# Layer-norm sums on ScalarE and part of the expert combination on TensorE, in a two-layer decoder trunk

## The chip, the cores and the metric

The kernel runs on one NeuronCore of a Trainium2 chip. The metric is the device time of one execution, in microseconds. The core has TensorE (PE) for products, VectorE (DVE), ScalarE (ACT) and GpSimd (POOL), a DMA system with 16 engines, and SyncE (SP), which issues most transfers.

## The reference, cut to what matters

512 tokens of width 1024 pass through two layers, first one with stick-breaking attention, then one with a causal convolution; both also attend to 256 memory tokens. Each layer ends so:

```
y = concatenate([mix, mem_out], -1) @ w_o
x = layer_norm(ALPHA * x + y, ln_g[0], ln_b[0])     # "residual" below
f = moe_ffn(x, router_w, router_bias, w_in, w_out)  # best 2 of 16 experts
x = layer_norm(ALPHA * x + f, ln_g[1], ln_b[1])     # "combination" below
```

where f of a token is g0 * (row of its first expert) + g1 * (row of its second), and the layer norm subtracts the mean over the 1024 features, divides by the root of the variance plus 1e-5, multiplies by ln_g and adds ln_b.

## The kernel before

The program is written by hand for each engine: each has its own list of instructions, and the lists meet only through semaphores. So the order on an engine is the order in its list, and a wait holds up everything behind it on that engine. Tokens lie in `xrow`, four tiles (t = 0 to 3) of 128 tokens by 1024 features.

Products of float32 accuracy are made from split halves: ACT rounds a piece (xh, wh), DVE takes the rest (xl, wl), PE multiplies three times (L1389 to L1391). The plain float32 products that concern us (`ident`, `ones`) are issued as two records each.

**Residual.** The output projection makes tiles 0 and 1 in a first sweep over the weights and tiles 2 and 3 in a second, in PSUM banks 4 to 7. For tiles 2 and 3 DVE does in turn `add(t)` (L989), `norm_head` (two `bn_stats`, `bn_aggr`, plus epsilon; L951 to L959), `norm_mid` (L961 to L970: subtract the mean and multiply by ln_g, L965; wait for GpSimd's reciprocal root, L492; multiply by it and add ln_b, L969). Each finished row tile (`row_ready`) is transposed by PE (L1351), copied to `xT` half by ACT (L563) and half by DVE (L815, behind both norms in DVE's list), and goes to the router (L1538).

**Experts.** Sixteen experts run in a loop that handles 128 tokens each; the two that follow one another use alternate buffers. Their output rows go to DRAM (L675, L679).

**Combination.** When the last expert's rows are in DRAM, GpSimd issues eight indirect gathers (L549), two for each tile, j = 2t + k. `combine` (L1208 to L1219) handles the tiles in order on DVE: two multiply-adds (L1213) with the gate as the scalar, then `norm_head` and `norm_mid`. After layer 0 each finished tile is transposed by PE into a pair of PSUM banks (two pairs in turn), rounded by ACT (`x_high`, L589), and DVE takes the rest (`x_low`, L822), which frees the pair for the tile after next. After layer 1 each tile is stored (L437). The stage ends the program.

Of the kernel before, what the change touches and what calls it, by code (L numbers as in the profile page):

```python
# [53 lines left out]
TABLES = E // PER_TABLE  # L54
FAR_DVE = 5 * (ROUNDS - 1) * E + 1
# [38 lines left out]
def build(nc, x, mem, router_w, router_bias,  # L94
# [12 lines left out]
    with ExitStack() as ctx:  # L107
# [82 lines left out]
        def part(start, *shape):  # L190
# [25 lines left out]
        hTh, hTl = (m[:, :, :].rearrange("p i (k n) -> p i k n", k=FK) for m in (mem_h, mem_l))  # L216
        placed = mqT[:, 0, 0:(TT + 1) * E]
# [50 lines left out]
            sem(n) for n in ("mu_mm", "mu_v", "yc_v", "sq_a", "var_mm", "var_v", "lnv_a", "rsb_v", "z_v", "mix_a"))  # L268
        out_done = sem("out_done")
# [61 lines left out]
        def expert_rows(w, e, c):  # L331

            view = w.rearrange("e (c k p) n -> c e p k n", k=PIECE, p=P)[c]
            if isinstance(e, int):
                return view[e]
            return view[bass.ds(e, 1)].rearrange("e p k n -> p (e k) n")

# [104 lines left out]
        def _(pool):  # L442
# [52 lines left out]
            for layer in range(2):  # L495
                if layer == 1:
                    pool.wait_ge(yg_v, 2 * TT)
# [58 lines left out]
        def _(act):  # L556
# [28 lines left out]
            def x_high(layer):  # L585
                for t in range(TT):
# [69 lines left out]
            def moe(layer):  # L656
# [79 lines left out]
            for layer in range(2):  # L736
# [66 lines left out]
                moe(layer)  # L803
                if layer == 0:
                    x_high(1)
# [3 lines left out]
        def _(dve):  # L809
# [161 lines left out]

            def mix_low(layer, i):
# [9 lines left out]
            def residual(layer):  # L982
# [95 lines left out]
            def slots_and_gates(layer):  # L1078
# [30 lines left out]
                step(v_.tensor_tensor(near_gate[:, :, :], near_gate[:, :, :], gate[:, :, :], ALU.mult))  # L1109
# [98 lines left out]
            def combine(layer):  # L1208
                i = 2 * layer + 1
                for t in range(TT):  # L1210
                    for k in range(2):
# [3 lines left out]
                        dve.wait_ge(yg_v, 2 * t + k + 1 + layer * 2 * TT)  # L1215
                    norm_head(i, t)
                    norm_mid(i, t)
                    if layer == 0 and t >= 2:
                        x_low(1, t - 2)  # L1219
# [117 lines left out]
        def _(pe):  # L1337
# [391 lines left out]

            for layer in range(2):  # L1730
# [6 lines left out]
                moe(layer)  # L1737
                if layer == 0:
                    for t in range(TT):
                        x_transpose(2, t)  # L1740
# [25 lines left out]
```

## Time and profile before

| | |
|---|---|
| Median of three runs | 1492.48 us (1488.99 to 1496.05) |
| The profiled execution | 1485.81 us, span 1484.1 us |
| Residual of tiles 2 and 3, layer 0, from the last products to the first router product of tile 2 | 381.3 to 394.0 us |
| Combination of layer 0, from the first gather to the last tile's transposes | 749.2 to 786.8 us |
| Combination of layer 1, from the first gather to the end | 1446.9 to 1484.1 us |

Times in the profile count from the start of the span. A row of the timeline gives the start, the duration, the engine, the line, what is written and read, and in brackets how long the engine had been idle and what released it. The rows of neighbours on one engine overlap by up to 0.1 us.

### The profile page before, as it was taken

Reading aid. Unit: us, or ns where it says so; the run is one execution under the profiler, and the core shown is the slowest. Engines: PE = TensorE matmul, PEld = TensorE weight load, DVE = VectorE, ACT = ScalarE, POOL = GpSimd, SP = SyncE. Lnnn points to the kernel's source line nnn. Section 1 sums busy time; section 2 is a strip of 40 time slices with the busy share of each in tenths; the row PEclk is TensorE's granted clock in tenths of the full one; section 3 lists DMA queues with packets and bytes.
Section 4 is the critical chain, followed back from the end, with each engine's and each line's share of the span. In section 5 each row is a group of like instructions: output and inputs, shape, how many; then the busy total and the mean of one; then the engine's idle time right before and its main releaser. Section 6 shows DMA issues by size and latency. Waiting matters only on the chain.

```text
span 1484.1 us, 16247 instructions
## 1 busy us (share of the span) xinstructions
PE 1255.8 (85%) x5769; PEld 998.2 (67%) x5769; DVE 992.3 (67%) x1036; ACT 744.1 (50%) x889; POOL 107.7 (7%) x153
## 2 busy tenths in 40 slices
PE   4999999788657999999917999999856799999980
PEld 4878778456546788888715787766644688888860
DVE  2133342566477888888754878776656788888857
ACT  2113332343235677777513767547322577777750
POOL 0001101000010000000030000000011000000003
PEclk8999999999668999999957999999966899999995
DMA  9321111000657899999940210100066699999944
GB/s 312 116 85 58 57 57 57 29 0 0 226 185 269 322 412 397 412 395 404 345 147 29 86 53 33 56 31 0 1 227 250 223 358 412 400 403 404 388 162 170
DMA packets 98943, 295.68 MB, mean 199 GB/s; under 512 B 6948, under 2 KB 33572, under 8 KB 98886
## 3 DMA queue, kind: packets, MB, share of 16 engines
q1 hardware_dynamic: 87366, 252.96, 45.6%
q0 software_dynamic: 6912, 25.17, 4.5%
q10 hardware_dynamic: 4608, 16.78, 2.8%
q8 instruction: 37, 0.61, 0.2%
q14 instruction: 20, 0.16, 0.0%
HBM read 271.82 MB, written 23.07 MB: 199 GB/s over the span
## 4 chain that ended last, share of the span: by engine, by line
PE 69%; DVE 14%; ACT 6%; issue 3%; POOL 2%; DMA 2%; SPq 1%; ACTq 1%; POOLq 0%; DVEq 0%
PE ps L1389 20%; PE ps L1391 19%; PE ps L1390 19%; DVE wl L1130 3%; ACT wh L687 3%; PE ps L1570 2%; PE ps L1444 2%; ACT arena L675 2%; DVE wl L980 1%; POOL arena L549 1%; DVE stats L955 1%; PE ps L1384 1%; PE ps L1467 1%; POOL rstd L492 1%; PE ps L1456 1%
## 5 line engine op out<-in xcount | busy, mean ns | idle before, releaser
L1130 DVE TENSOR_TENSOR xl<-ring,xh 128x2048 fp32r<-128x2048 f32 x128 | 292.5, 2285 | 29.1 <-ACT xh L687 28.8
L687 ACT CAST xh<-ring 128x2048 fp32r<-128x2048 f32 x128 | 244.0, 1908 | 43.4 <-PE ps L1391 42.2
L1130 DVE TENSOR_TENSOR wl<-ring,wh 128x2048 fp32r<-128x2048 f32 x64 | 146.6, 2291 | 59.6 <-ACT wh L687 58.0
L1389 PE MATMUL ps<-xh,xgTh 128*128 128x512 f32 x376 | 155.2, 413 | 25.9 <-DVE xl L1130 15.6
L687 ACT CAST wh<-ring 128x2048 fp32r<-128x2048 f32 x64 | 122.3, 1911 | 64.6 <-PE ps L1391 47.4
L1390 PE MATMUL ps<-xh,xgTl 128*128 128x512 f32 x376 | 151.3, 402 | 0.0
L1391 PE MATMUL ps<-xl,xgTh 128*128 128x512 f32 x376 | 151.2, 402 | 0.0
L1389 PE MATMUL ps<-xh,wh 128*128 128x512 f32 x288 | 116.3, 404 | 3.5 <-DVE wl L827 3.4
L1391 PE MATMUL ps<-xl,wh 128*128 128x512 f32 x288 | 113.1, 393 | 0.0
L1390 PE MATMUL ps<-xh,wl 128*128 128x512 f32 x288 | 113.0, 393 | 0.0
L597 ACT CAST wh<-ring 128x1024 fp32r<-128x1024 f32 x44 | 45.6, 1047 | 128.0 <-PE ps L1391 113.6
L1389 PE MATMUL ps<-wh,xh 128*128 128x256 f32 (+1 forms) x256 | 91.0, 355 | 21.1 <-DVE wl L980 15.8
L1389 PEld LDWEIGHTS ps<-xh,xgTh 128*128 128x128 f32 x376 | 73.4, 195 | 41.8 <-issue 27.1
L1391 PE MATMUL ps<-wl,xh 128*128 128x256 f32 (+1 forms) x256 | 88.2, 344 | 0.0
L1390 PE MATMUL ps<-wh,xl 128*128 128x256 f32 (+1 forms) x256 | 88.0, 344 | 0.0
L1391 PEld LDWEIGHTS ps<-xl,xgTh 128*128 128x128 f32 x376 | 73.5, 195 | 16.5
L1390 PEld LDWEIGHTS ps<-xh,xgTl 128*128 128x128 f32 x376 | 73.7, 196 | 14.6
L504 POOL DMA_INDIRECT arena<-rows,slot_tok x32 | 41.6, 1300 | 525.8 <-PE ps L1570 479.4
L827 DVE TENSOR_TENSOR wl<-ring,wh 128x1024 fp32r<-128x1024 f32 x44 | 53.1, 1221 | 31.7 <-ACT wh L597 31.7
L1389 PEld LDWEIGHTS ps<-wh,xh 128*128 128x128 f32 x256 | 50.0, 196 | 35.3 <-issue 30.4
L1351 PE MATMUL ps<-ident,xrow 128*128 128x128 f32 x128 | 26.5, 382 | 48.8 <-DVE xrow L969 26.9
L1389 PEld LDWEIGHTS ps<-xh,wh 128*128 128x128 f32 x288 | 54.6, 190 | 18.9 <-issue 7.3
(224 smaller groups left out, 2593.2 us busy)
## 6 DMA issues: line engine op xcount, KB each, us to landing
ring<-in_l_moe_w_in SPq DMA_DIRECT2D x128, 1024.0 KB, 7.4
ring<-in_l_moe_w_out SPq DMA_DIRECT2D x64, 1024.0 KB, 7.6
ring<-in_l_w_in SPq DMA_DIRECT2D x22, 1024.0 KB, 5.2
near<-arena ACTq DMA_DIRECT2D x32, 512.0 KB, 6.6
ring<-in_l_w_o SPq DMA_DIRECT2D x10, 1024.0 KB, 4.7
ring<-in_l_mem_wkv SPq DMA_DIRECT2D x4, 1024.0 KB, 12.4
rows<-xrow SPq DMA_DIRECT2D x8, 512.0 KB, 11.1
xrow<-in_x SPq DMA_DIRECT2D x4, 512.0 KB, 5.1
```

The lines of the kernel that those rows point to most:

```text
L504: g.indirect_dma_start(out=xg[0:CAP, par, :], in_=rows_dram[layer], out_offset=None, in_offset=bass.IndirectOffsetOnAxis(ap=slot_tok[0:CAP ...
L597: a.copy(wh[:, :, u % 2, :], unit_raw(u)).then_inc(wh_a, 1)
L675: a.copy(yo[:, par, :], ps[:, 4:6, :].rearrange("p b n -> p (b n)")).then_inc(y_a, 1)
L687: a.copy(wq_h[q % 3], ring[:, slot_of(n), :]).then_inc(wq_a, 1)
L827: v_.tensor_tensor(wl[:, :, u % 2, :], unit_raw(u), wh[:, :, u % 2, :].bitcast(F32), ALU.subtract).then_inc(wl_v, 1)
L1130: v_.tensor_tensor(wq_l[q % 3], ring[:, slot_of(n), :], wq_h[q % 3].bitcast(F32), ALU.subtract).then_inc(chunks_used, 1)
L1351: ins = t_.transpose(ps[:, first + (t % 2) * 2 + b, k * P:(k + 1) * P], xrow[:, t, (4 * b + k) * P:(4 * b + k + 1) * P], ident[:, :])
L1389: t_.matmul(dst, hi, moving_hi, start=first, stop=False)
L1390: t_.matmul(dst, lo, moving_hi, start=False, stop=False)
L1391: return t_.matmul(dst, hi, moving_lo, start=False, stop=last)
L1444: ins = t_.matmul(ps[:, 2 + kb, at:at + n], (neg_tri if other == kb else neg_one)[:, :], soft[:, o:o + n], start=False, stop=True, skip_gr ...
L1570: ins = t_.transpose(ps[:, 6 + k // 4, (k % 4) * P:(k % 4) * P + CAP], xg[0:CAP, par, k * P:(k + 1) * P], ident[0:CAP, 0:CAP])
```

## The change

Three parts.

1. For tiles 2 and 3 of each residual and for all four tiles of each combination, the sums for the norm come from ACT: a Copy scaled by -1/1024 with an accumulated sum gives the negative mean, then a Square of (x - mean) with an accumulated sum gives 1024 times the variance. DVE divides and adds epsilon, and does the two passes that apply the norm.
2. In the combination PE makes ALPHA * x + g0 * y0 + g1 * y1 for tiles 1 and 2 (layer 0) or 1, 2 and 3 (layer 1): two products of 512 columns with the identity and four with diagonal matrices that hold the gates, in PSUM. Tile 0 (and 3 in layer 0) stays on DVE. ACT makes the diagonals, four or six copies of 128x128, behind the second expert's step.
3. The order of DVE, ACT and PE in the combination is written anew; in the residual both adds come first.

```diff
+PE_ROWS = ((1, 2), (1, 2, 3))
+            def row_stats(i, t, rows, scratch):
+                if i:
+                    act.wait_ge(var_a, i)
+                a.activation(scratch, rows, ACT.Copy, scale=-1.0 / D, accum_out=mv[:, t, 0:1]).then_inc(mean_a, 1)
+                act.wait_ge(mean_a, i + 1)
+                a.activation(scratch, rows, ACT.Square, bias=mv[:, t, 0:1], accum_out=mv[:, t, 1:2]).then_inc(var_a, 1)
+            def added_stats(layer, t):          # ACT
+                if t in PE_ROWS[layer]:
+                    act.wait_ge(sum_mm, added_by_pe(layer, t))
+                else:
+                    act.wait_ge(yg_v, by_dve(layer, t))
+                row_stats(layer * 6 + 2 + t, t, added(layer, t), wh_f[:, 0:D])
...
+                act.wait_ge(gates_v, layer + 1)  # ACT, behind step(1, 1) of the experts
+                for n, t in enumerate(PE_ROWS[layer]):
+                    for kk in range(2):
+                        a.activation(gate_turn[2 * n + kk], ident[:, :], ACT.Copy, scale=near_gate[:, kk, t:t + 1]).then_inc(turn_a, 1)
...
+                residual_stats(layer, 2)         # ACT, behind the last wo_high
+                residual_stats(layer, 3)
                 xT_half(layer, 2)
                 xT_half(layer, 3)
...
+                for t in range(TT):              # ACT, behind the experts
+                    if layer == 0 and t == TT - 1:
+                        x_high(1, (0,))
+                    added_stats(layer, t)
                 if layer == 0:
-                    x_high(1)
+                    x_high(1, (1, 2, 3))
...
-                for t in range(2, TT):           # DVE, residual
-                    add(t)
-                    norm_head(2 * layer, t)
-                    norm_mid(2 * layer, t)
+                add(2)
+                add(3)
+                for t in (2, 3):
+                    norm_variance(layer * 6 + t - 2, t)
+                    norm_scaled(t, xrow[:, t, :])
+                norm_last(2 * layer, 2)
+                norm_last(2 * layer, 3)
...
+                add_outputs(0)                   # DVE, combination
+                scaled(0)
+                scaled(1)
+                norm_last(i, 0)
+                if layer == 0:
+                    add_outputs(3)
+                scaled(2)
+                norm_last(i, 1)
+                if layer == 0:
+                    x_low(1, 0)
+                scaled(3)
+                norm_last(i, 2)
+                norm_last(i, 3)
+                if layer == 0:
+                    x_low(1, 1)
...
+            def add_outputs(layer):              # PE
+                pe.wait_ge(x_final, layer + 1)
+                pe.wait_ge(y_a, E + layer * E)
+                for n, t in enumerate(PE_ROWS[layer]):
+                    pe.wait_ge(turn_a, 2 * (len(PE_ROWS[0]) * layer + n) + 2)
+                    for half in range(2):
+                        cols = slice(half * 512, half * 512 + 512)
+                        t_.matmul(ps[:, 2 * n + half, :], ident[:, :], xrow[:, t, cols], start=True, stop=False)
+                    for k in range(2):
+                        pe.wait_ge(yg_in[2 * t + k], 16 * (layer + 1))
+                        for half in range(2):
+                            cols = slice(half * 512, half * 512 + 512)
+                            ins = t_.matmul(ps[:, 2 * n + half, :], gate_turn[2 * n + k], yg[:, 2 * t + k, cols], start=False, stop=(k == 1))
+                    ins.then_inc(sum_mm, 1)
```

`scaled(t)` is `norm_variance` (a 128x1 operation that waits for `var_a`) and `norm_scaled` (one pass, reading PSUM where PE made the tile); `norm_last(t)` is the pass of L969 with its wait for GpSimd. In layer 1 GpSimd's clearing of three pads waits for DVE's and PE's sums of layer 0.

## Rows read from the trace of the kernel before

**Rows 1.** The page: span, and busy time of PE, DVE and ACT
```profile
span 1484.1 us, 16247 instructions
PE 1255.8 (85%) x5769; PEld 998.2 (67%) x5769; DVE 992.3 (67%) x1036; ACT 744.1 (50%) x889; POOL 107.7 (7%) x153
```
**Rows 2.** Stretches: width, busy PE, PEld, DVE, ACT, POOL, then granted clock, DMA share, GB/s
```profile
742.00:753.00 11.00, 0.06 (x1) 0.00 (x0) 0.00 (x0) 2.29 (x2) 2.88 (x4) 0.66 0.49 167
753.00:786.00 33.00, 5.88 (x24) 4.71 (x24) 28.25 (x36) 3.51 (x6) 11.98 (x12) 0.50 0.31 110
1451.00:1484.00 33.00, 0.00 (x0) 0.00 (x0) 26.57 (x32) 0.00 (x0) 10.47 (x9) 0.50 0.45 170
```
**Rows 3.** Timeline of the residual, layer 0, tiles 2 and 3
```profile
381.31 1.37 DVE L989 SCALAR_TENSOR_TENSOR xrow<-xrow,ps 128x512 f32<-128x512 f32 x2 [2.71 <-PE ps L1391]
382.72 1.29 DVE L955 BATCH_NORM_STATS2 stats<-xrow 128x6 f32<-128x512 f32 x2
...
384.51 1.52 POOL L492 TENSOR_TENSOR rstd<-mv,minus_half 128x1 f32<-128x1 f32 x1 [24.73 <-DVE mv L959]
...
387.41 1.97 PE L1351 MATMUL ps<-ident,xrow 128*128 128x128 f32 x8 [0.61 <-DVE xrow L969]
...
391.93 1.28 DVE L969 SCALAR_TENSOR_TENSOR xrow<-xrow,rstd,lnp 128x1024 f32<-128x1024 f32 x1 [0.44 <-POOL rstd L492]
393.14 0.68 DVE L815 COPY arena<-ps 128x512 f32<-128x512 f32 x1
```
**Rows 4.** Timeline of the combination, layer 0
```profile
751.68 0.94 POOL L549 DMA_INDIRECT arena<-near,near_i  x1 [0.30 <-issue]
...
755.74 1.28 DVE L1213 SCALAR_TENSOR_TENSOR xrow<-arena,near_gate,xrow 128x1024 f32<-128x1024 f32 x1 [0.88 <-DMA arena<-near,near_i]
...
758.69 1.27 DVE L965 SCALAR_TENSOR_TENSOR xrow<-xrow,mv,lnp 128x1024 f32<-128x1024 f32 x1
759.37 1.40 POOL L549 DMA_INDIRECT arena<-near,near_i  x1 [0.30 <-issue]
...
786.80 1.94 PE L1351 MATMUL ps<-ident,xrow 128*128 128x128 f32 x8 [6.44 <-DVE xl L822]
```
**Rows 5.** Timeline of the combination, layer 1
```profile
1449.37 0.94 POOL L549 DMA_INDIRECT arena<-near,near_i  x1 [0.30 <-issue]
...
1479.75 1.28 DVE L969 SCALAR_TENSOR_TENSOR xrow<-xrow,rstd,lnp 128x1024 f32<-128x1024 f32 x1 [0.44 <-POOL rstd L492]
```
**Rows 6.** The eight gathers of layer 0: from issue to landing
```profile
DMA to landing us min/median/max: 4.3/5.9/6.2
```
**Rows 7.** Groups of ACT instructions by line and shape
```profile
L597 ACT CAST wh<-ring 128x1024 fp32r<-128x1024 f32 x44 | 45.6, 1047 | 128.0 <-PE ps L1391 113.6 <-DMA ring<-in_l_w_in 14.5
L675 ACT COPY arena<-ps 128x1024 f32<-128x1024 f32 x32 | 32.5, 1016 | 43.5 <-PE ps L1391 43.5
L633 ACT ACTIVATE probs<-ps,mstat 128x256 f32<-128x256 f32 x32 | 14.7, 472 | 24.1 <-DVE mstat L898 24.1
L633 ACT ACTIVATION_READ_ACCUMULATOR probs<-ps,mstat 128x1 f32 x32 | 6.5, 203 | 0.0
L628 ACT ACTIVATE arena<-ps 128x256 f32<-128x256 f32 x8 | 3.1, 385 | 1.1 <-PE ps L1444 1.1
```
**Rows 8.** Timeline of PE: plain float32 products, then the start of the convolution layer
```profile
991.76 7.03 PE L1723 MATMUL ps<-mixT,ones 128*128 128x512 f32 x16
...
792.69 0.63 PE L1390 MATMUL ps<-xh,wl 128*128 128x512 f32 x1
...
796.87 0.39 PE L1391 MATMUL ps<-xl,wh 128*128 128x512 f32 x1
```
**Rows 9.** Timeline of ACT: diagonals of the convolution; then the fourth expert of layer 0
```profile
809.36 0.39 ACT L748 ACTIVATE diag_l<-ident,lt 128x128 fp32r<-128x128 f32 x1
809.65 0.39 ACT L747 ACTIVATE diag_h<-ident,convc 128x128 fp32r<-128x128 f32 x1
...
508.06 0.60 ACT L665 ACTIVATE arena<-ps 128x512 f32<-128x512 f32 x1 [0.81 <-PE ps L1391]
```

More of the change, by code:

```diff
@@ L216, in build @@
         hTh, hTl = (m[:, :, :].rearrange("p i (k n) -> p i k n", k=FK) for m in (mem_h, mem_l))
+        gate_turn = [kTm[:, 0, :, :].rearrange("p a m -> p (a m)")[:, i * P:(i + 1) * P] for i in range(4)]
+        gate_turn += [vm[:, 0, :, :].rearrange("p a m -> p (a m)")[:, i * P:(i + 1) * P] for i in range(2)]
         placed = mqT[:, 0, 0:(TT + 1) * E]
@@ L336, in expert_rows, with added_by_pe, added, by_dve @@
             return view[bass.ds(e, 1)].rearrange("e p k n -> p (e k) n")
+        def added_by_pe(layer, t):
+            rows = PE_ROWS[layer]
+            return len(PE_ROWS[0]) * layer + rows.index(t) + 1 if t in rows else None
+        def added(layer, t):
+            if t in PE_ROWS[layer]:
+                bank = 2 * PE_ROWS[layer].index(t)
+                return ps[:, bank:bank + 2, :].rearrange("p b n -> p (b n)")
+            return xrow[:, t, :]
+        def by_dve(layer, t):
+            before_t = [u for u in range(TT) if u < t and u not in PE_ROWS[layer]]
+            return 2 * ((TT - len(PE_ROWS[0])) * layer + len(before_t) + 1)
         def blk(kb):
@@ L583, in wo_high, with residual_stats, x_high @@
                 a.copy(out_h[st % 2], wo_raw(layer, st)).then_inc(wo_h_a, 1)
[L585 to L586 removed]
+            def row_stats(i, t, rows, scratch):
[5 more added lines that the diff above has]
+            def added_stats(layer, t):
+                if t in PE_ROWS[layer]:
+                    act.wait_ge(sum_mm, added_by_pe(layer, t))
+                else:
+                    act.wait_ge(yg_v, by_dve(layer, t))
+                row_stats(layer * 6 + 2 + t, t, added(layer, t), wh_f[:, 0:D])
+            def residual_stats(layer, t):
+                act.wait_ge(op_v, 2 * t + 2 + layer * 2 * TT)
+                row_stats(layer * 6 + t - 2, t, xrow[:, t, :], arena[:, 4096:4096 + D])
+            def x_high(layer, tiles=range(TT)):
+                for t in tiles:
                     for b in range(2):
@@ L970, in norm_mid, with norm_scaled, norm_variance, norm_last @@
                                         op0=ALU.mult, op1=ALU.add).then_inc(row_ready, 1)
+            def norm_scaled(t, rows):
+                v_.scalar_tensor_tensor(out=xrow[:, t, :], in0=rows, scalar=mv[:, t, 0:1], in1=lnp[:, 0, :],
+                                        op0=ALU.add, op1=ALU.mult).then_inc(v_order, 1)
+                own.n = own.n + 1
+            def norm_variance(s, t):
+                dve.wait_ge(var_a, s + 1)
+                v_.tensor_scalar(mv[:, t, 1:2], mv[:, t, 1:2], 1.0 / D, LN_EPS, ALU.mult, ALU.add).then_inc(ln_var, 1)
+            def norm_last(i, t):
+                dve.wait_ge(ln_rs, i * TT + t + 1)
+                own.wait()
+                v_.scalar_tensor_tensor(out=xrow[:, t, :], in0=xrow[:, t, :], scalar=rstd[:, t:t + 1], in1=lnp[:, 1, :],
+                                        op0=ALU.mult, op1=ALU.add).then_inc(row_ready, 1)
             def mix_low(layer, i):
@@ L1209, in combine, with add_outputs @@
                 i = 2 * layer + 1
-                for t in range(TT):
+                own.wait()
+                dve.nop().then_inc(x_final, 1)
+                def add_outputs(t):
                     for k in range(2):
@@ L1214, in combine, with scaled @@
                                                 in1=xrow[:, t, :], op0=ALU.mult, op1=ALU.add).then_inc(yg_v, 1)
[L1215 to L1219, printed above, removed]
+                        dve.wait_ge(yg_v, by_dve(layer, t) - 1 + k)
+                def scaled(t):
+                    s = layer * 6 + 2 + t
+                    if t == 0:
+                        dve.wait_ge(ln_in, 32 * (i + 1))
+                    norm_variance(s, t)
+                    norm_scaled(t, added(layer, t))
+                add_outputs(0)
[13 more added lines that the diff above has]
+                    x_low(1, 1)
             def conv_taps(ct, first, last):
@@ L1737, in _ @@
                 moe(layer)
+                add_outputs(layer)
                 if layer == 0:
```

8 lines of the change are left out of this document (6 added, 2 removed).

## The prediction, made before the changed kernel was run

> **What bounds the kernel now.** I read the page first: PE is busy 85% of the span, DVE 67%, ACT 50% [rows 1]. An average says little about four short stretches where PE stands still, so I took stretches next. From 753 to 786 us PE works 5.9 of 33 us and DVE 28.3; from 1451 to 1484 PE works not at all and DVE 26.6. ACT has 3.5 and 0 us there [rows 2]. The two combinations are DVE's alone, with two idle engines beside it. The chain of waits says the same: it runs through DVE's passes and GpSimd's root from the first gathered tile to the transposes or the end. In the timeline the period of a tile is 7.2 us: two gated adds 2.6, two `bn_stats` 1.3, two small operations and the wait for the root 2.1, two passes of 1.28 minus overlap. The residual of tiles 2 and 3 is the same on a small scale: DVE is held from 381.3 to 393.8 us, and PE's next router product waits for its copy at 393.14 [rows 3]. The residual (13 us) comes twice, the combinations (38 and 37 us) once each, so some 100 us are touched; the rest of the program moves as a block. I price each stretch by writing its new timeline out.
>
> **Prices.** DVE pass of 128x1024: 1.28 us, the same from PSUM as I take it (no such shape in the trace; a pass of 512 columns that reads PSUM takes 0.69, two in a row 1.37 [rows 3], so 1.2 to 1.4).
> ACT sums: a plain pass of 128x1024 takes 1.05 from SBUF and 1.02 from PSUM. No pass of that width with a sum is in the trace. With a sum, a 128x256 pass takes 472 ns against 385 without, and is followed by an accumulator read of 203 ns that starts 0.09 early [rows 7]. Added at 1024 columns: about 1.25 a pass, and as Square waits for the mean, 2.55 from SBUF or 2.5 from PSUM for a tile. Bounds: 2.1 (two plain passes) and 4.7 (if the sum costs per column, 0.34 ns each, and both reads, and another 1 us of handing over). I take 2.55, nearest to the rows.
> PE sums: 16 records of plain float32 with 512 columns take 7.03 us at the full clock, so a product (two records) 0.86; at the low clock the split products step from 0.23 to 0.43 us, so 1.7 [rows 8]. After a gap PE is at 1.2 GHz: the granted clock is 0.50 from 753 us on and on average 0.66 in the gap before [rows 2]. At the start of the convolution it works at the low clock from 792.1 to 796.5 us, and then at 2.4 GHz [rows 8]. I take the same 4.4 us; other bursts rise after 3.1 (the first expert).
> Gathers: landing 4.3 us after issue for the first, 5.9 in the median, 6.2 at most [rows 6]; I take 5.9 for tile 1. Issue is unchanged.
>
> **Residual, each layer.** add(2) ends at 382.68 as now, add(3) at 384.05. ACT is free (its last weights are rounded at 377.2) and sums tile 2 to 385.3, tile 3 to 387.9. DVE: small operation and pass of tile 2 to 386.7, of tile 3 from 387.9 to 389.3, last pass of tile 2 to 390.6, of tile 3 to 391.9. Tile 2 is thus *later* for PE than now (387.35): its transposes run 390.65 to 392.65, and DVE's half of `xT` ends at 393.35 instead of 393.82 [rows 3]. Gain 0.5; twice 1.0. Bounds 0 to 1.3 per layer, the latter if ACT takes 2.1. Behind that everything to the router moves as a block. Rows of tile 3 go to DRAM 1.3 us sooner, which nobody waits for: the router's choices on DVE come between.
>
> **Combination, layer 0.** DVE's adds for tile 0 end at 757.0 as now [rows 4]. ACT sums tile 0 to 759.6; DVE's pass to 761.0. PE made its two identity products for tile 1 long before; the rows of j = 2 land at 751.68 + 5.9 = 757.6. Four products: 4.4 us at the low clock do 2.6 of them, 1.4 more take 1.2, so tile 1 is ready at 763.3. Tile 2: six at 0.86, at 768.5. ACT sums tile 1 to 765.85, and because DVE's list has scaled(1) before norm_last(0), tile 0 is finished only at 768.5, against 762.7 now. Then DVE: two adds for tile 3 to 771.1; tile 2 was summed by ACT 768.6 to 771.1, its pass to 772.5; last pass of tile 1 to 773.8; x_low(0) to 775.0 (its rounding by ACT 771.1 to 772.3); ACT sums tile 3 to 774.9, pass to 776.4; last pass of tile 2 to 777.6; of tile 3 to 778.9; x_low(1) to 780.1. Now PE may transpose tile 3, as it does today at 786.80 [rows 4]. Gain 6.65.
> From it goes one stall. GpSimd's operations are held while DVE runs a pass with two SBUF inputs: the eighth gather is issued in 1.40 us instead of 0.94 under the pass of L965, ending 0.8 after it [rows 4], and a root takes 1.52 under such a pass [rows 3]. The root of tile 3 falls under its own pass and, if it can't slip in between, under the last pass of tile 2 too: 0.45 us of waiting for norm_last(3). I pay it: gain 6.2.
> The Trainium skill (SBUF — State Buffer, "SBUF: two separate sides") calls the port pair of VectorE and GpSimd an exclusive lock held for the whole instruction; the rows agree, and by it the stall is full, by a reading where GpSimd slips in it is 0.
> Bounds of this stretch: 1 (PE slow, below) to 9.
>
> **Combination, layer 1.** j = 2 lands at 1449.37 + 5.9 = 1455.3 [rows 5, 6]. PE sums tile 1 to 1461.0, tile 2 to 1466.1, tile 3 to 1471.3; PE, not DVE, sets the pace (5.2 a tile against 2.5 on ACT and 2.6 on DVE). ACT sums tile 3 to 1473.85, DVE: small operation and pass to 1475.2, norm_last(2) to 1476.5, norm_last(3) to 1477.8. Here the pass of tile 3 reads PSUM and the root gets through under it. Today's last pass ends at 1481.03 [rows 5]. Gain 3.2. Two tiles are now stored within 1.3 us; the last store takes 3.1 us today, I leave it so (0 to 0.5 more).
>
> **The diagonals.** Four copies in layer 0, six in layer 1, spaced 0.29 us [rows 9]: 1.2 and 1.75 us put into ACT's list ahead of the fourth expert's Silu, where ACT idles 0.81 us waiting for PE [rows 9]. The rest, 0.4 and 1.0, makes the next roundings late, which ACT then regains in two more waits for PE of 0.35 and 0.97 us in the timeline. Cost 0; without that cover 1.4 together. DVE's gates were done some 27 us before.
>
> **Sum.** 1.0 + 6.2 + 3.2 = 10.4 us. Span 1484.1 - 10.4 = 1473.7; the profiled execution 1485.8 becomes 1475.4. The median of the runs stands 6.7 us above that execution, so I predict 1492.5 - 10.4 = 1482.1.
>
> **Rivals.**
> *PE stays at 1.2 GHz through the sums.* Then tile 1 of layer 1 takes 4 x 1.7, the next two 10.3 each: 1482.7, and the end is at 1489.2, 8.1 us later than now; layer 0 gains 0 (tile 2 ready at 774.7). With the residual's 1.0 the kernel is 7.1 us slower: 1499.6. For it: 0.50 all over these stretches. Against it: PE has nothing to do there now, and every burst of products in the trace rises. It decides from where tile 3's sum of layer 1 is later than 1474.5. Chance 0.09.
> *PE is at full clock from its first gated product.* Tile sums 2.3 us sooner: 8.5 + 5.4 + 1.0 = 14.9, so 1477.6. For it: the identity products lie in the gap; against: they end 12 us before the rows land. Chance 0.11.
> *ScalarE becomes the bound.* At 4.7 us a tile, 2.1 more: the residual loses 3.7 net per layer, the combinations 4 and 2 us of their gain. 10.4 - 8.4 - 6 = -4: 1496.5. Little speaks for it. Chance 0.06.
> *The rest eats it.* The expert loop loses the 1.4, hand-overs cost 0.2 each on some 15 steps of the chains: gain 6: 1486.5. Chance 0.08.
> *My forecast*: 0.66, its own range 1478 to 1486.
>
> **Chances and range.** Half a per cent is 7.5 us, about what a measurement of this kernel can tell from no change. Faster by more: five sixths of the forecast, all of the second rival, some of the fourth: 0.69. Within: the rest of the forecast, most of the fourth, the third and part of the first: 0.26. Slower by more: 0.05. The range reaches to the second rival and halfway into the fourth and third: 1475 to 1489.
>
> **What would show it.** Residual: accumulator reads on ACT, two a tile, 2.5 us a tile; transposes of tile 2 near 390.6 and DVE's copy half a microsecond sooner. Combination: PE's granted clock above 0.5 after about 762 and 1460 us; tile 3's last product near 1471; no DVE `bn_stats` there; 768 us for tile 0's first transposes in layer 0; DVE idle before `norm_scaled` on ACT, on PE's account. Loop of the experts: PE without new waits around the fourth expert. It is wrong if gathers land much later than 5.9 us after issue, if PE's clock stays low, or if an ACT tile takes over 3 us.

## The result, and the profile of the changed kernel

The changed kernel takes 1473.68 us (median of 4 runs, 1472.08 to 1478.38), the kernel before 1491.7 us in the same comparison (4 runs, 1488.99 to 1496.05). The ratio is 0.988, with a 95% interval of 0.985 to 0.991: 18 us faster, where 10.4 were forecast, and the time lies 1.3 us below the range of 1475 to 1489. The change is faster by more than half a per cent, as expected with a chance of 0.69.

The profiled execution of the changed kernel took 1478.38 us (span 1476.6), at the slow end of its runs, and that of before 1485.81, below all runs of its median. Subtracting one profile from the other gives only 7.5 us. Both the 18 and the 7.5 are therefore looked into below.

The page of the changed kernel, against [rows 1]:

```profile
span 1476.6 us, 16386 instructions
...
PE 1291.1 (87%) x5829; PEld 1011.3 (68%) x5829; DVE 961.8 (65%) x990; ACT 776.1 (53%) x948; POOL 104.7 (7%) x153
```

DVE has lost 31 us, ACT gained 32, PE 35. PE's busy time includes work at half speed. Three stretches, the last two about where those of [rows 2] now lie (width, then busy PE, PEld, DVE, ACT and POOL, then granted clock, DMA share and GB/s):

```profile
744.00:755.00 11.00, 7.72 (x23) 4.42 (x21) 0.00 (x0) 2.29 (x2) 0.00 (x0) 0.81 0.85 301
757.00:787.00 30.00, 15.45 (x44) 8.37 (x44) 17.21 (x20) 12.04 (x21) 12.39 (x15) 0.67 0.40 141
1447.00:1476.00 29.00, 15.89 (x32) 6.77 (x32) 13.00 (x14) 9.36 (x16) 8.14 (x9) 0.79 0.52 192
```

In the combinations DVE is down from 28.3 and 26.6 us to 17.2 and 13.0, and PE's mean granted clock is up from 0.50 to 0.67 and 0.79. DVE no longer fills the stretch. The first row isn't the same piece of program as the first of [rows 2]: it begins 12.5 us ahead of the first gather, not 7.2, and most of its 7.72 us of PE are the last expert's products. The identity products of tile 1 are 2.86 us of it, from 751.04. The timeline of the residual of layer 0, against [rows 3]:

```profile
388.79 2.73 DVE L1055 SCALAR_TENSOR_TENSOR xrow<-xrow,ps 128x512 f32<-128x512 f32 x4 [4.15 <-PE ps L1483]
...
390.19 1.06 ACT L611 ACTIVATE arena<-xrow 128x1024 f32<-128x1024 f32 x1 [7.00 <-DVE xrow L1055]
...
392.79 1.27 DVE L1024 SCALAR_TENSOR_TENSOR xrow<-xrow,mv,lnp 128x1024 f32<-128x1024 f32 x1
...
396.61 2.48 DVE L1035 SCALAR_TENSOR_TENSOR xrow<-xrow,rstd,lnp 128x1024 f32<-128x1024 f32 x2
397.95 1.57 PEld L1443 LDWEIGHTS ps<-ident,xrow 128*128 128x128 f32 x8 [3.24 <-DVE xrow L1035]
...
399.95 0.69 DVE L866 COPY arena<-ps 128x512 f32<-128x512 f32 x1 [0.87 <-PE ps L1443]
```

All four half adds stand together (2.73 us), ACT sums a tile in 2.43 us (390.19 to 392.62 with the last read), each DVE pass waits for it, and the copy of `xT` begins 11.2 us after the first add, where it began 11.8 after it. The combination of layer 0, against [rows 4]:

```profile
756.54 0.94 POOL L571 DMA_INDIRECT arena<-near,near_i  x1 [75.75 <-DMA near<-arena]
...
759.03 0.94 POOL L571 DMA_INDIRECT arena<-near,near_i  x1 [0.30 <-issue]
...
763.15 1.93 POOL L571 DMA_INDIRECT arena<-near,near_i  x1 [0.30 <-issue]
...
765.43 5.47 PE L1835 MATMUL ps<-arena,kTm 128*128 128x512 f32 x8 [11.53 <-DMA arena<-near,near_i]
...
770.93 1.02 ACT L611 ACTIVATE wh<-ps 128x1024 fp32r<-128x1024 f32 x1 [4.21 <-PE ps L1835]
...
773.38 1.27 DVE L1024 SCALAR_TENSOR_TENSOR xrow<-ps,mv,lnp 128x1024 f32<-128x1024 f32 x1
...
774.76 1.29 DVE L1035 SCALAR_TENSOR_TENSOR xrow<-xrow,rstd,lnp 128x1024 f32<-128x1024 f32 x1
...
776.08 1.03 ACT L611 ACTIVATE wh<-ps 128x1024 fp32r<-128x1024 f32 x1 [2.80 <-PE ps L1835]
...
782.67 1.52 POOL L513 TENSOR_TENSOR rstd<-mv,minus_half 128x1 f32<-128x1 f32 x1 [3.29 <-DVE mv L1030]
...
783.89 2.48 DVE L1035 SCALAR_TENSOR_TENSOR xrow<-xrow,rstd,lnp 128x1024 f32<-128x1024 f32 x2
...
787.72 1.93 PE L1443 MATMUL ps<-ident,xrow 128*128 128x128 f32 x8 [0.52 <-DVE xl L873]
```

The rows for tile 1 are issued at 759.03 and land 6.4 us later. The four gated products then take 5.47 us, ACT picks the tile up at 770.93, and the next at 776.08: 5.15 us a tile, with ACT idle in between. The last transposes start 31.2 us after the first gather, against 37.6. The combination of layer 1, against [rows 5]:

```profile
1442.64 0.94 POOL L571 DMA_INDIRECT arena<-near,near_i  x1 [71.19 <-DMA near<-arena]
...
1451.26 0.50 PEld L1835 LDWEIGHTS ps<-arena,kTm 128*128 128x128 f32 x2 [10.85 <-DMA arena<-near,near_i]
...
1456.89 1.02 ACT L611 ACTIVATE wh<-ps 128x1024 fp32r<-128x1024 f32 x1 [4.07 <-PE ps L1835]
...
1462.04 1.02 ACT L611 ACTIVATE wh<-ps 128x1024 fp32r<-128x1024 f32 x1 [2.80 <-PE ps L1835]
...
1467.19 1.02 ACT L611 ACTIVATE wh<-ps 128x1024 fp32r<-128x1024 f32 x1 [2.79 <-PE ps L1835]
...
1469.57 0.15 DVE L1030 TENSOR_SCALAR mv<-mv 128x1 f32<-128x1 f32 x1 [2.41 <-ACT wh L613]
...
1469.80 0.55 POOL L513 TENSOR_TENSOR rstd<-mv,minus_half 128x1 f32<-128x1 f32 x1 [4.60 <-DVE mv L1030]
1471.02 2.48 DVE L1035 SCALAR_TENSOR_TENSOR xrow<-xrow,rstd,lnp 128x1024 f32<-128x1024 f32 x2
```

The three sums of PE are picked up at 1456.89, 1462.04 and 1467.19. Everything after the last is one chain: 2.4 us on ACT, 1.4 on DVE with a root on GpSimd (0.55) beside it, and two passes, of which the first is tile 2's. That one could have run earlier. DVE idles for 2.41 us ahead of tile 3's small operation (at 1469.57), and tile 2's root had been ready since 1465.2, but the list has `scaled(3)` ahead of `norm_last(2)`. So the order of the list alone puts some 1.2 us on the path, by this estimate from the rows; no run changes that order by itself.

**Where the 18 us are.** I cut each trace at five landmarks (the first add of tile 2 in a residual, the copy of `xT` behind it, the first gather, the first product of the convolution, the end of the last pass). Times in us:

```
stretch                                        before  before,   changed  changed,
                                                       repeated           repeated
start to the first add of tile 2, layer 0      381.31  386.81    388.79   382.30
residual tail, layer 0                          11.82   11.82     11.17    11.16
first gather of layer 0 to the convolution      42.92   42.05     36.10    35.80
residual tail, layer 1                          11.82   11.82     11.16    11.17
first gather of layer 1 to end of last pass     34.15   34.25     30.86    30.48
last pass to the end                             3.04    3.03      3.15     3.14
all other stretches together                   999.0   999.9     995.4    996.2
from the first add to the end                 1102.8  1102.8    1087.9   1087.9
```

The first row is code that the change doesn't touch and that runs before it; it scatters by 7.5 us in these four executions. It explains why two single profiles differ by only 7.5 us. Behind it the sum of each kernel repeats within 0.1 us, though single stretches differ by up to 0.9, and the change is worth 14.9 us: 11.3 in the stretches that were rewritten (means of the two traces), 3.6 in the rest, which is the same in both kernels but for the diagonals in ACT's list.

### The profile page after: what moved, and what is told of

It reads as the page before. It is cut to its first block, busy times and chain, and to the rows that moved or that the text cites. A ratio compares the mean times of both kernels' runs of the same rounds, so it can differ in the third digit from the quotient of the medians.

```text
span 1476.6 us, 16386 instructions
## 1 busy us (share of the span) xinstructions
PE 1291.1 (87%) x5829; PEld 1011.3 (68%) x5829; DVE 961.8 (65%) x990; ACT 776.1 (53%) x948; POOL 104.7 (7%) x153
## 4 chain that ended last, share of the span: by engine, by line
PE 72%; DVE 13%; ACT 7%; DMA 3%; issue 2%; SPq 1%; ACTq 1%; POOL 0%; DVEq 0%; POOLq 0%
PE ps L1481 20%; PE ps L1483 18%; PE ps L1482 18%; DVE wl L1200 3%; ACT wh L728 3%; PE ps L1536 2%; PE ps L1662 2%; ACT arena L716 2%; DVE wl L1046 1%; PE ps L1835 1%; PE ps L1559 1%; PE ps L1575 1%; PE ps L1476 1%; PE ps L1548 1%; PE ps L1630 1%
## 5 line engine op out<-in xcount | busy, mean ns | idle before, releaser
L1482 PEld LDWEIGHTS ps<-xh,xgTl 128*128 128x128 f32 x376 | 73.5, 196 | 14.5
L526 POOL DMA_INDIRECT arena<-rows,slot_tok x32 | 42.5, 1328 | 526.4 <-PE ps L1662 476.5
L1481 PE MATMUL ps<-wh,mem_h 128*128 128x512 f32 x152 | 61.1, 402 | 3.4 <-DVE wl L1046 2.6
```

Of the source, the lines that this page charges most:

```text
L526: g.indirect_dma_start(out=xg[0:CAP, par, :], in_=rows_dram[layer], out_offset=None, in_offset=bass.IndirectOffsetOnAxis(ap=slot_tok[0:CAP ...
L1481: t_.matmul(dst, hi, moving_hi, start=first, stop=False)
L1482: t_.matmul(dst, lo, moving_hi, start=False, stop=False)
```

## The experiments

Each was timed in five rounds against the kernel before. "Stretch" figures are counted as in the table above; the one for layer 1 runs to the end of the last pass.

**Both kernels again.** No edit.

> The changed kernel once more, to see how much of the 18 us between the medians is the change. Theory 1: the change itself is worth 11.5 us (0.7 in each residual, 6.8 and 3.3 in the combinations, as its profile against that of before shows) and the other 6 us are low-clock stretches that each execution meets or misses in code that both kernels share; then the three stretches repeat to 0.3 us, and the place of tile 2's first residual add (381.3 us before, 388.8 after) scatters by several us between executions. Rival, theory 2: the change also raises TensorE's clock in what follows; then the shared code up to that add takes the same time as in before's profile within 1 us, and the gain over five rounds stays at 16 to 20 us with the excess in the expert loops and the convolution.

> The kernel before, unchanged, as one more profile of it and to see the scatter of the comparison. Theory 1: ratio 1.00 within 0.002; its profile has other low-clock stretches than the first, so that its span differs from 1484.1 by 3 to 8 us with all of the difference in stretches where the granted clock differs. Rival: the span repeats within 1 us, and the 6 us belong to the change.

The changed kernel: 1476.71 us (6 runs), ratio 0.990 (0.987 to 0.992), so 14.5 us. The kernel before under a new name: 1491.06, ratio 0.999 (0.997 to 1.001). The same changed kernel thus has medians of 1473.7 and 1476.7 in two comparisons, and the second lies inside the range. Some 3 of the 18 us are a draw; 14.5 to 14.9 is what the second comparison and the traces agree on. Neither theory of the first expectation holds whole. The first row scatters and the rewritten stretches give 11.3 us for 11.5, as theory 1 had it, but 3.6 us more show in the shared code in both traces of each kernel, where theory 2 looked for them, without its 16 to 20 us. The difference between the two spans of the kernel before (5.5 us) lies in the first row, as expected, with 20.5 and 37.5 us at 1.2 GHz.

**The residual alone.** Of the changed kernel only the residual's part, on the kernel before (DVE's list shown; ACT's sums come with it):

```diff
-                for t in range(2, TT):
-                    add(t)
-                    norm_head(2 * layer, t)
-                    norm_mid(2 * layer, t)
+                add(2)
+                add(3)
+                for t in (2, 3):
+                    norm_variance(layer * 2 + t - 2, t)
+                    norm_scaled(t, xrow[:, t, :])
+                norm_last(2 * layer, 2)
+                norm_last(2 * layer, 3)
```

> Part 1 in the residual alone; the combination is that of before. Theory 1: 0.7 us in each of two layers, 1.4 in all, ratio 0.999. Rival (the excess comes from the residual, where the earlier adds or the idle VectorE move the start of the experts): 3 us or more, 0.998 or below.

1486.37 us, ratio 0.996 (0.994 to 0.998). The residual tails are 11.17 us in both layers, 0.65 less each; the combinations are untouched (41.6 and 35.0). From the first add to the end 1100.2 against 1102.8: twice the 1.3 us of the tails, the rest mostly in the stretch from the copy of `xT` to the first Silu of layer 1 (49.47 us, before 50.67 and 50.78). By the medians it is 4.8 us, which is the rival's number and not the 1.4 expected; the traces don't put it into the residual.

**The combination alone.** All the rest of the change, with the residual as before.

> The combination as changed, with the residual of before. Theory 1: 6.8 and 3.3 us in the two combinations, ratio 0.993. Theory 2 (the clock in what follows): 14 us or more, 0.990 or below, with TensorE at the full clock sooner in the convolution behind it than in before.

1479.48 us, ratio 0.992 (0.989 to 0.995). Residual tails 11.83, combinations 35.65 and 31.19 us: in layer 0 their full gain without the residual's, in layer 1 3.0 us of the 3.5. From the first add to the end 1091.6. The two parts, 2.6 and 11.2, add to 13.8 of the 14.9; the 1.1 that are missing are within what the shared code scatters.

**Idle products in the shared code.** What is left is 3.6 us in code that is the same but for the diagonals. Two stretches of layer 1 hold most (a Silu on ACT marks each expert): from the copy of `xT` to the first Silu 50.78 us before and 48.93 changed, and from the fourth expert's Silu to the first gather 239.41 and 237.82. PE's granted clock differs there. Kernel before, stretches as above:

```profile
1117.00:1124.00 7.00, 3.54 (x12) 2.88 (x13) 2.94 (x2) 1.01 (x1) 1.14 (x2) 0.50 0.81 291
1124.00:1131.00 7.00, 7.00 (x38) 5.13 (x36) 5.31 (x6) 1.91 (x1) 0.00 (x0) 0.73 0.46 162
1435.00:1439.00 4.00, 4.00 (x11) 3.20 (x12) 0.00 (x0) 0.00 (x0) 0.00 (x0) 0.57 0.09 37
```

Changed kernel:

```profile
1117.00:1124.00 7.00, 4.55 (x15) 3.62 (x14) 4.27 (x3) 1.01 (x1) 0.94 (x1) 0.50 0.81 295
1124.00:1131.00 7.00, 4.97 (x41) 3.59 (x40) 6.09 (x5) 3.81 (x2) 0.00 (x0) 0.99 0.56 186
1431.00:1435.00 4.00, 2.71 (x12) 2.23 (x13) 0.69 (x1) 0.51 (x1) 0.00 (x0) 1.00 0.33 133
```

From 1124 to 1131 us both stand at about the same place of the program, at the end of the router's gap; PE had little to do ahead of it and stood at 1.2 GHz. The kernel before is still there for half the stretch (0.73) and PE busy for all 7.00 us of it; in the changed kernel PE is at 2.4 GHz (0.99). At 1435 the kernel before has another dip, with PE busy for the whole 4 us at 0.57; the changed kernel has none in the last experts. To test it, I put ten products with the identity, whose results nobody reads, into PE's waits around the router, the first experts and the last one of each layer, in both kernels (`fill` below; six places, one shown):

```diff
+            def fill(n, bank=3):
+                for _ in range(n):
+                    t_.matmul(ps[:, bank, :].rearrange("p (a n) -> p a n", a=4), ident[:, :],
+                              ident[:, :].unsqueeze(1).to_broadcast([P, 4, P]), start=True, stop=True)
...
                 ins.then_inc(rt_mm, 1)
+                fill(3)
                 pe.wait_ge(pick_v, 1 + layer)
```

> The kernel before, with idle products by TensorE (identity by identity, 512 columns, results unused) in its waits of the router (three, then one, one, two and one around the expert tables) and two ahead of the last expert's second product. Theory 1 (the 4 us of the gain that lie outside the rewritten code are TensorE's clock): the stretches from the router to the fourth expert and to the first gather take in before_warm and after_warm the same time to 0.7 us in layer 1 too, where before and after differ by 1.7 and 1.5. Rival (they come from elsewhere, such as earlier weight loads): the differences stay 1.2 us or more in each. Against before itself 3 to 6 us faster, if the first expert's products then run at the full clock.

> The changed kernel with the same idle products. Against before_warm theory 1 expects 11 to 12 us less, the rewritten stretches alone (1.3 in the residuals, 6.2 to 6.8 and 3.4 in the combinations); the rival expects 15 as between the kernels without them.

The kernel before gained: 1485.72 us, ratio 0.996 (0.994 to 0.998). The changed one did not: 1476.08, ratio 0.989 (0.986 to 0.992). With the idle products in both, the stretch to the first Silu is 48.80 and 48.70 us, and the time at 1.2 GHz in it 24.4 and 24.8 us; the difference of 1.85 us is gone. The last experts differ by 0.4 instead of 1.6. So the difference in these two places went with the difference in the clock. Counted to the fourth Silu, as the expectation has it, the kernels are not within 0.7 us: the changed one takes 1.1 more, mostly by the diagonals (see below). The change is then worth 9.6 us by the medians (1485.72 less 1476.08) and 6.6 us by the two traces, both under the 11 to 12 expected. In the traces the stretches that were rewritten differ by 10.3 and the shared code by 3.7 the other way (991.8 and 995.5). Of the 3.7, 2.1 lie in the convolution layer (284.07 and 286.19 us from its first product to the first add of tile 2, with 6.2 and 11.6 us at 1.2 GHz) and 1.1 are the diagonals. The 3.6 us are no fixed bonus of the change: they have either sign. In the twelve traces without these products the time to the first Silu of layer 1 goes with its time at 1.2 GHz (eight are shown; the other four repeat the columns of 38.3 and 39.0 within 0.07):

```
at 1.2 GHz, us   37.6   37.9   38.3   38.9   39.0   39.1   41.0   41.1
stretch, us      48.71  48.93  49.12  49.47  49.47  49.50  50.67  50.78
```

The slope is 0.58 us for each microsecond. A longer stretch also holds more low time, so this alone doesn't say which follows which; the idle products do. The slope is no price of low clock as such, since the idle products take the low time from 41 to 24 us and leave the stretch at 48.8, which fits a price that is paid only where PE is the bound. "All other stretches together" is 995.4 to 999.9 us over those traces, and the last kernel below, which has most of the change, stands at 999.3.

**The gap filled.** To test the price of tile 1 (four products that find PE at 1.2 GHz), twelve more products with the identity ahead of the wait for the rows, in both combinations of the changed kernel:

```diff
+                for _ in range(12):
+                    t_.matmul(ps[:, 7, :], ident[:, :], xrow[:, 1, 0:512], start=True, stop=True)
```

> The changed kernel with twelve idle products of 512 columns on TensorE between the last expert and the first gated product, so that it isn't idle for 12 us there. If the clock of the first gated products is what makes tile 1 take 5.5 us: tile sums end 1.9 us sooner in both layers, 3.8 us in all, ratio to before 0.987. Rival (the clock falls anyhow, or rows land too late to use it): no change against the changed kernel within 0.7 us in either stretch.

1473.59 us, ratio 0.987 (0.985 to 0.990). Stretches 33.40 and 28.95 us, 2.4 to 2.7 and 1.5 to 1.9 less. The twelve (24 records, from 1428.87) bring PE to tile 1's rows at 2.4 GHz in layer 1:

```profile
1428.87 10.54 PE L1827 MATMUL ps<-xrow,ident 128*128 128x512 f32 x24 [1.19 <-ACT arena L716]
...
1439.24 1.88 PE L1832 MATMUL ps<-xrow,ident 128*128 128x512 f32 x4
...
1441.21 3.70 PE L1837 MATMUL ps<-arena,kTm 128*128 128x512 f32 x8
```

Four gated products (eight records) take 3.70 us instead of 5.47 and 5.59. What PE's clock costs at tile 1 comes back at the end nearly in full, so PE's sums do set the pace in the changed kernel. In layer 0 the stretch gains 0.6 to 0.9 us more than the four products do; from where was not traced.

**Two tiles on PE in layer 1, tile 3 moved forward.** DVE has room in layer 1, so tile 3 goes back to it, ahead of tiles 1 and 2. DVE's list of layer 1 finishes each tile before it begins the next (not shown):

```diff
-PE_ROWS = ((1, 2), (1, 2, 3))
+PE_ROWS = ((1, 2), (1, 2))
+TURN = ((0, 1, 2, 3), (0, 3, 1, 2))
```

> The changed kernel with two of four tiles on TensorE in layer 1 as well; VectorE adds tile 3 there while TensorE sums tile 1, and the tiles are finished in the order 0, 3, 1, 2. If TensorE's pace of 5.2 us a tile ends layer 1 (theory 1), the last pass ends 5.2 to 6.4 us sooner after the first gather than in the changed kernel (30.5 to 30.9 us there, 24.5 to 25.5 here). Rival: VectorE and ScalarE take over as the bound and it gains under 2.5 us.

1473.7 us, ratio 0.988 (0.985 to 0.991). Layer 1 takes 28.11 us, 2.4 to 2.8 less, not the 5.2 to 6.4 expected. The timeline shows why:

```profile
1454.16 1.28 DVE L1287 SCALAR_TENSOR_TENSOR xrow<-arena,near_gate,xrow 128x1024 f32<-128x1024 f32 x1 [0.79 <-DMA arena<-near,near_i]
...
1455.38 3.60 PE L1848 MATMUL ps<-arena,kTm 128*128 128x512 f32 x8
...
1457.00 1.06 ACT L612 ACTIVATE wh<-xrow 128x1024 fp32r<-128x1024 f32 x1 [6.85 <-DVE xrow L1287]
...
1459.51 1.02 ACT L612 ACTIVATE wh<-ps 128x1024 fp32r<-128x1024 f32 x1
```

DVE waits for tile 3's rows until 1454.16, and ACT stands idle for 6.85 us in front of tile 3's sums, though PE had tile 1 ready at 1453.8. The order was wrong by one place: rows issued last were asked for first.

**Order 0, 1, 3, 2.** `TURN = ((0, 1, 2, 3), (0, 1, 3, 2))`, DVE's list of layer 1 with the adds of tile 3 ahead of `scaled(1)`, and `norm_last(0)` and `norm_last(1)` each right behind the `scaled` of its tile; `norm_last(3)` stays behind `scaled(2)`.

> The changed kernel with two tiles (1 and 2) on TensorE in layer 1 and the finishing order 0, 1, 3, 2, so that VectorE's additions of tile 3 stand behind those of tile 0 in time and ScalarE does tile 3's sums ahead of tile 2's. Theory (what held the last run back was ScalarE waiting 6.85 us for tile 3's rows while tile 1's sum lay ready): from the first gather of layer 1 to the start of the last pass 24.8 to 25.6 us, where the changed kernel shows 30.5 to 30.9 and the order 0, 3, 1, 2 showed 28.1; ratio to before 0.984 to 0.986. Rival (another bound, VectorE or the landing of the rows, holds it): 27.5 us or more, ratio 0.9875 as in the last run.

1472.28 us, ratio 0.987 (0.984 to 0.991). Layer 1 takes 26.35 us to the end of the last pass, 25.1 to its start. (The expectation mixed the two: its 28.1 and 30.5 to 30.9 are counted to the end, its 24.8 to 25.6 to the start.) The start lies within the expected 24.8 to 25.6, but counted alike at both ends the gain over the changed kernel is 4.1 to 4.5 us and not the 5.2 to 6.4 of the first theory, and the ratio is a little above the 0.984 to 0.986 expected:

```profile
1455.22 1.02 ACT L612 ACTIVATE wh<-ps 128x1024 fp32r<-128x1024 f32 x1 [3.68 <-PE ps L1848]
...
1456.17 2.60 DVE L1287 SCALAR_TENSOR_TENSOR xrow<-arena,near_gate,xrow 128x1024 f32<-128x1024 f32 x2 [1.40 <-DMA arena<-near,near_i]
...
1458.81 1.06 ACT L612 ACTIVATE wh<-xrow 128x1024 fp32r<-128x1024 f32 x1 [1.24 <-DVE xrow L1287]
...
1461.33 1.02 ACT L612 ACTIVATE wh<-ps 128x1024 fp32r<-128x1024 f32 x1
...
1463.79 1.27 DVE L1025 SCALAR_TENSOR_TENSOR xrow<-ps,mv,lnp 128x1024 f32<-128x1024 f32 x1
...
1465.16 2.48 DVE L1036 SCALAR_TENSOR_TENSOR xrow<-xrow,rstd,lnp 128x1024 f32<-128x1024 f32 x2
```

Tile 1's sums begin at 1455.22 while the rows of tile 3 are still under way, and ACT starts the next two tiles 3.6 and 2.5 us apart instead of 5.15.

**The same with the gap filled.** Both edits.

> The same order with the idle products of the filled gap in both layers. If the pace of TensorE's first gated tile still matters with the new order: layer 1 at 24.0 to 25.0 us, and the stretch from the first gather of layer 0 to the first product of the convolution at 33.4 us as with the filled gap alone; ratio to before 0.983 to 0.984. Rival (in the new order VectorE sets the pace in layer 1, so the filled gap brings nothing there): layer 1 equal to the run without the idle products within 0.3 us, only layer 0 shorter by 2.5 us.

1468.18 us, ratio 0.986 (0.982 to 0.990). Layer 0 takes 34.17, 1.5 less than without; layer 1 25.87, 0.5 less. Counted to the start of the last pass layer 1 is at 24.6, inside the expected 24.0 to 25.0, but layer 0 is 0.8 above its 33.4, the ratio is above the 0.983 to 0.984, and the 0.5 is much less than the 1.5 to 1.9 that the filled gap brought in the old order: PE sets the pace only in part.

**ScalarE's sums without TensorE's adds.** All four tiles are added by DVE, the order spread (ACT's first roundings for the convolution move forward by one tile with it):

```diff
-PE_ROWS = ((1, 2), (1, 2, 3))
+PE_ROWS = ((), ())
...
+                add_outputs(1)
                 scaled(0)
-                scaled(1)
+                add_outputs(2)
                 norm_last(i, 0)
...
+                scaled(1)
+                add_outputs(3)
```

> ScalarE's sums in both norms, but all four tiles of the combination added by VectorE, none by TensorE, with the additions spread between the norm steps. Theory (VectorE's freed statistics passes are the whole gain, TensorE's part isn't needed): VectorE then has 16 additions of about 1.3 us and 4 last passes, so from the first gather of layer 1 to the last pass 26 to 28 us against 30.5 to 30.9 of the changed kernel, and 33.5 to 35.5 us in layer 0 against 35.8 to 36.1. Rival (TensorE's part carries the gain): 31 us or more in layer 1 and 38 us or more in layer 0, toward the 34.2 and 42 to 43 of before.

1469.31 us, ratio 0.986 (0.982 to 0.990). (The expectation miscounts: 8 adds and 8 passes of the norm, 16 in all.) Layer 0 takes 33.97 us and layer 1 27.34, against 35.8 to 36.1 and 30.5 to 30.9 with PE's help. The window from the first gather of layer 1 to the last pass:

```profile
1437.00:1464.50 27.50, 0.00 (x0) 0.00 (x0) 20.35 (x20) 9.57 (x16) 15.28 (x12) 0.50 0.59 210
```

PE does nothing. DVE works 20.35 of the 22.7 us from its first add (1441.69) to the end of the last pass (1464.42); the rest are short waits for rows and roots, so DVE is the bound. PE's adds, as the changed kernel orders them, are not needed for the gain and cost some of it.

**TensorE's adds without ScalarE's sums.** PE adds as in the changed kernel, DVE takes the statistics with `bn_stats` (of PSUM for PE's tiles), the residual stays changed. The order of DVE's list changes too: each tile is finished before the next is begun.

> TensorE's additions through the gates' diagonals as in the changed kernel, but the norm of the combination by VectorE's statistics as before (the residual keeps ScalarE's sums). Theory (TensorE's pace of about 5.2 us a tile sets the end, and VectorE has room for its statistics behind it): layer 1 at 30 to 31.5 us, layer 0 at 36.5 to 38.5 us, so nearly the changed kernel's time. Rival (the statistics come on top, since they run behind the last tile on the path): layer 1 at 33 us or more, and the larger part of the gain there is ScalarE's.

1478.42 us, ratio 0.991 (0.988 to 0.994). Layer 0 takes 37.26 us, as expected. Layer 1 takes 28.22, less than either theory expected and 2.3 to 2.6 less than the changed kernel, though PE's pace is the same. Its end:

```profile
1465.71 3.60 PE L1846 MATMUL ps<-arena,vm 128*128 128x512 f32 x8
...
1469.35 1.30 DVE L1299 BATCH_NORM_STATS2 stats<-ps 128x6 f32<-128x512 f32 x2 [0.84 <-PE ps L1846]
1470.68 0.21 DVE L1301 BATCH_NORM_AGGREGATE mv<-stats 128x2 f32<-128x12 f32 x1
...
1472.37 1.28 DVE L1031 SCALAR_TENSOR_TENSOR xrow<-xrow,rstd,lnp 128x1024 f32<-128x1024 f32 x1
```

From the last sum of PE to the end of the last pass it is 4.30 us (1469.35 to 1473.65), in the changed kernel 6.31 (1467.19 to 1473.50). DVE takes both statistics in 1.30 + 0.21 us, where ACT needs 2.4 for its two passes one after the other, and tile 2's last pass doesn't stand in the way. Of the 2.0 us between the two ends, 0.8 are the statistics (1.64 us from the start to tile 3's first pass, against 2.45) and 1.2 are that last pass, so the order of the list, which has nothing to do with who makes the sums.

In one table, with the gain in each combination against the mean of the two traces of before (42.5 and 34.2 us):

```
kernel                                   layer 0   layer 1
changed                                     6.5       3.5
changed, gap filled                         9.1       5.3
two tiles on PE, order 0, 1, 3, 2           6.8       7.9
the same, gap filled                        8.3       8.3
ACT's sums only, all adds on DVE            8.5       6.9
PE's adds only, statistics on DVE           5.2       6.0
```

In the third and fourth line only layer 1 was reordered. In the last line 1.2 us of layer 1 are the order of DVE's list. The three fastest kernels (1468.2, 1469.3 and 1472.3 us, measured on another chip than the changed kernel's 1476.7) are faster than both kernels of the comparison by their medians; their ratios to the kernel before have intervals that overlap the changed kernel's (0.985 to 0.991), so the lead over that one is shown by the stretches alone.

## Why the prediction was wrong

**The step that failed** is "the rest of the program moves as a block". From the first add to the end the kernel lost 14.9 us; 11.3 lie in the rewritten stretches, for which the sum said 10.4, and 3.6 net in stretches that were counted at nothing. The 3.6 hold two things: the diagonals, which cost 1.1 us (below), and some 4.7 us the other way. Most of these go with the places at which PE stands at 1.2 GHz in the shared code; in the two places of layer 1 that hold most, the idle products took the difference away together with the difference in the clock. What sets these places was not isolated. On top, the first comparison drew some 3 us more than the second, which is chance. Either of the two is enough to put 1473.7 below 1475; with the second comparison's 1476.7 the range would have held. A range for a kernel whose shared code scatters by 4.5 us with the place of the low clock, and whose untouched beginning scatters by 7.5, had to be wider downward by about as much.

**Residual.** Forecast 0.5 a layer, measured 0.65 to 0.66, inside the bounds of 0 to 1.3. Tile 2's transposes begin 9.2 us after the first add (forecast 9.3). ACT took 2.43 us a tile, not 2.55: that term was a little too dear.

**Combination, layer 0.** Forecast 6.2, measured 6.5 (5.9 to 7.1 by the pair of traces taken). Tile 1 was ready 14.4 us after the first gather (forecast 14.1): its rows landed 6.4 us after issue instead of 5.9. The last pass ended 29.8 after it (forecast 29.7). The 0.45 us paid for GpSimd's root weren't lost: the root of tile 3 ran from 782.67 to 784.19 under tile 3's own pass and slipped in where the next began, and the two last passes stand back to back at 783.89 (2.48 us). The reading of the Trainium skill (SBUF — State Buffer, "SBUF: two separate sides"), an exclusive lock for the whole of an instruction, agrees with the durations, since roots took 1.52 us under a pass with two SBUF inputs and 0.55 under passes that read PSUM; the full stall that the prediction drew from it did not come.

**Combination, layer 1.** Forecast 3.2, measured 3.3 to 3.8. From the first gather to tile 1's sum 14.2 us (forecast 14.1), to tile 3's 24.5 (24.4), to the last pass's end 30.86 (30.9). The chain of steps was the forecast one. What the forecast didn't ask is whether that chain was needed: moving tile 3 back to DVE takes 4 us more out. It also wrote norm_last(2) into the chain behind tile 3's sums without asking why it has to stand there; that is 1.2 us of the 30.9, by the estimate above.

**The diagonals.** Costed at nothing, because ACT's waits for PE were to take them in. This step failed too, if by little: they cost 0.3 us in layer 0 and 0.8 in layer 1, not far from the 1.4 together that the prediction gives without that cover. They lie between the third expert's Silu and the fourth's. From the third Silu to the fourth, and to the sixteenth, in us, over all fourteen traces:

```
diagonals          to the fourth      to the sixteenth
none, layer 0      17.99 to 18.02     236.23 to 236.37
four, layer 0      18.26 to 18.31     236.47 to 236.67
none, layer 1      17.99 to 18.07     237.03 to 237.19
four, layer 1      18.27 to 18.30     237.34 to 237.46
six, layer 1       18.84 to 18.89     237.86 to 238.68
```

What is lost at the fourth Silu isn't regained. In the changed kernel, layer 1:

```profile
1195.71 1.27 ACT L760 ACTIVATE kTm<-ident,near_gate 128x128 f32<-128x128 f32 x4
1196.89 0.68 ACT L760 ACTIVATE vm<-ident,near_gate 128x128 f32<-128x128 f32 x2
...
1204.82 0.60 ACT L706 ACTIVATE arena<-ps 128x512 f32<-128x512 f32 x1 [1.36 <-PE ps L1483]
```

ACT waits longer for PE ahead of the fourth Silu than it did before (1.36 us against 0.80), so PE is late as well: the roundings behind the diagonals, which PE needs, come late. Counted from the first Silu the loss can't be seen (66.41 us changed, 66.51 before), because the steps ahead of the diagonals took 47.55 and 48.45 us.

**The rivals.** PE did not stay at 1.2 GHz (0.67 and 0.79 in the windows above) and was not at the full clock from its first gated product: tile 1's four took 5.47 and 5.59 us, with the gap filled 3.70. ACT did not set the pace between PE's tiles: it idles 2.8 to 4.2 us ahead of each. "The rest eats it" was nearly right on the diagonals (1.1 of its 1.4), but the rest as a whole gave 3.6 more.

## What to carry to other kernels

When work moves to an idle engine, write out the chain behind the last unit of that engine, not only its load: here DVE alone, with its adds spread between the norm steps, had shorter combinations (33.97 and 27.34 us) than DVE with TensorE's help as the changed kernel orders it, where TensorE waits for late rows, starts at 1.2 GHz and hands over to a sum in two passes. With two tiles and the order 0, 1, 3, 2 the help does pay in layer 1 (26.35 us). Sort the units by when their input lands, so that no list asks first for what comes last, and let no finished unit wait in a list behind one whose input is still to come. Work put into an engine's waits is free only if nobody waits for what stands behind it. And where a profile has TensorE at half speed in shared code, allow some microseconds to either side for stretches that the change does not touch, and compare stretch by stretch rather than span by span.

## What the runs showed of the hardware

- A pass of ACT with a sum over 128x1024 takes 1.06 us (Copy from SBUF), 1.15 (Square), 1.02 and 1.11 from PSUM, and a read of the accumulator 0.19 that overlaps it by 0.1: next to nothing above the plain pass of 1.05 [rows 7].
- The table load in front of ACT's first sum takes 1.28 us, in ACT's wait for the gathered rows.
- GpSimd's root of 128x1 takes 0.55 us beside a DVE pass that reads PSUM, 1.52 beside one that reads two tiles of SBUF, and gets in between two such passes that stand back to back (782.67 to 784.19, the passes from 782.51 and 783.89).
- In twelve traces the stretches that were not rewritten took 995.4 to 999.9 us, by and large less where less of them was at 1.2 GHz (121.5 us of it in the shortest, 138.0 in the longest). The untouched beginning of the program took 381.31 us with 20.5 us at 1.2 GHz in one execution, and 388.79 with 41.0 in another; the kernel before alone shows 381.31 and 386.81.
